# Rotated scan states summed on GpSimd ahead of the output product, in a two-layer S5, attention and expert trunk

**Profile.** How to read it: one execution, slowest core, us unless ns; L and a number is a source line. 1 busy time by engine, 2 the same in 40 slices (tenths; PEclk the granted TensorE clock), 3 DMA queues, 4 the chain that set the end, 5 groups by cost and what they waited for, 6 DMA issues and landing times.

```text
span 1355.1 us, 18227 instructions
## 1 busy us (share of the span) xinstructions
PE 1165.5 (86%) x7390; PEld 522.2 (39%) x7391; DVE 418.4 (31%) x840; ACT 181.1 (13%) x373; POOL 171.1 (13%) x186
## 2 busy tenths in 40 slices
PE   7999999988977877686799999999798767787687
PEld 5455555424322332232264555554243212332232
DVE  5799532311101110011087894332021001100011
ACT  1422412100000000000015124130000000000000
POOL 1756400000000000000035672000000000000000
PEclk9999999998988888899899999999999888887988
DMA  8433657799999999999963326759999999999997
GB/s 279 166 125 125 249 240 298 317 428 388 429 428 428 429 428 429 428 428 427 414 222 146 115 113 249 328 230 384 426 398 427 428 430 426 429 429 427 430 423 304
DMA packets 64935, 462.31 MB, mean 341 GB/s; under 512 B 20616, under 2 KB 20720, under 8 KB 38512
## 3 DMA queue, kind: packets, MB, share of 16 engines
q1 hardware_dynamic: 64096, 461.44, 82.3%
q10 hardware_dynamic: 784, 0.09, 0.0%
HBM read 460.47 MB, written 1.05 MB: 341 GB/s over the span
## 4 chain that ended last, share of the span: by engine, by line
PE 53%; DMA 33%; DVE 6%; SPq 4%; issue 2%; ACT 1%; DVEq 0%; ACTq 0%
DMA pool_all<-in_w_gate_up_dram 30%; PE ps L1045 16%; PE ps L814 8%; PE ps L1059 5%; PE ps L848 4%; PE ps L873 4%; DMA pool_all<-in_w_down_dram 3%; SPq L517 3%; PE ps L987 3%; PE ps L1010 2%; PE ps L693 2%; PE ps L829 2%; PE ps L712 1%; PE ps L727 1%; PE ps L784 1%
## 5 line engine op out<-in xcount | busy, mean ns | idle before, releaser
L1045 PE MATMUL ps<-pool_all 128*32 128x512 f32 (+1 forms) x2816 | 360.3, 671 | 126.4 <-DMA pool_all<-in_w_gate_up_dram 126.4
L1045 PEld LDWEIGHTS ps<-pool_all 128*32 128x32 f32 x2816 | 95.7, 122 | 383.8 <-issue 383.3
L1059 PE MATMUL ps<-pool_all 128*32 128x512 f32 (+1 forms) x1408 | 164.6, 621 | 24.8 <-DMA pool_all<-in_w_down_dram 18.7
L1803 DVE SCALAR_TENSOR_TENSOR pool_all<-pool_all,ps 128x512 f32<-128x512 f32 x22 | 15.1, 687 | 500.3 <-ACT pool_all L1365 500.3
L814 PE MATMUL ps<-pool_all,hT 128*128 128x512 f32 x256 | 114.3, 598 | 0.0
L1365 ACT ACTIVATE pool_all<-ps 128x512 f32<-128x512 f32 x22 | 13.1, 597 | 644.3 <-PE ps L1045 644.3
L987 PE MATMUL ps<-pool_all,hT 128*128 128x128 f32 x704 | 89.0, 287 | 10.7 <-issue 10.5
L987 PEld LDWEIGHTS ps<-pool_all,hT 128*128 128x128 f32 x704 | 84.5, 200 | 30.7 <-issue 30.7
L1059 PEld LDWEIGHTS ps<-pool_all 128*32 128x32 f32 x1408 | 45.9, 114 | 129.0 <-issue 127.6
L2059 POOL TENSOR_TENSOR pool_all<-pool_all 128x512 f32<-128x512 f32 x64 | 80.0, 1286 | 25.1 <-DVE pool_all L1598 20.8
L1010 PE MATMUL ps<-pool_all 128*128 128x512 f32 x176 | 81.4, 605 | 0.0
(11 more groups left out here) (252 smaller groups left out, 988.2 us busy)
## 6 DMA issues: line engine op xcount, KB each, us to landing
pool_all<-in_w_gate_up_dram SPq DMA_DIRECT2D x110, 2048.0 KB, 28.8
pool_all<-in_w_down_dram SPq DMA_DIRECT2D x58, 2048.0 KB, 26.8
pool_all<-in_w_in_dram SPq DMA_DIRECT2D x14, 2048.0 KB, 13.0
pool_all<-in_w_gate_up_dram SPq DMA_DIRECT2D x24, 1024.0 KB, 15.5
pool_all<-in_w_gate_up_dram SPq DMA_DIRECT2D x24, 512.0 KB, 13.4
pool_all<-in_w_glu_dram SPq DMA_DIRECT2D x4, 2048.0 KB, 10.1
pool_all<-in_w_out_dram SPq DMA_DIRECT2D x4, 2048.0 KB, 11.9
pool_all<-in_w_down_dram SPq DMA_DIRECT2D x6, 1024.0 KB, 20.0
```

The source lines that it names most:

```text
L1045: mm = pe.matmul(ps[r, half], xT[:, k, r], lane_cols(n, TRIO * h, k % 4, half), start=(k == 0), stop=(k == KC - 1), skip_group_check=True)
L1059: mm = pe.matmul(ps[r, 2 + half], ffT[:, c, r], lane_cols(n, 2 * TRIO, c, half), start=(c == 0), stop=(c == 3), skip_group_check=True)
```

**Old kernel.**

- time, median of 3 runs (range): 1356.83 us (1356.13 to 1358.35)
- time of the profiled execution: 1356.94 us
- its span: 1355.1 us
- mean granted clock of TensorE: 0.938
- PE (TensorE) busy: 1165.5 us, 86%
- DVE (VectorE) busy: 418.4 us, 31%
- ACT (ScalarE) busy: 181.1 us, 13%
- POOL (GpSimd) busy: 171.1 us, 13%
- DMA over the span: 462.31 MB, mean 341 GB/s

**Computes.**

```python
bu_re = jnp.einsum('bsgh,gph->bsgp', ug, bbar_re)
bu_im = jnp.einsum('bsgh,gph->bsgp', ug, bbar_im)
_, _, s_re, s_im = lax.associative_scan(_complex_linear_combine, (a_r, a_i, bu_re, bu_im), axis=1)
y = (jnp.einsum('bsgp,ghp->bsgh', s_re, c_re.astype(jnp.float32))
     - jnp.einsum('bsgp,ghp->bsgh', s_im, c_im.astype(jnp.float32))
     + d_skip.astype(jnp.float32).reshape(SSM_GROUPS, SSM_GROUP_CH) * ug)
z = jax.nn.gelu(y.reshape(bsz, seq, SSM_WIDTH)).astype(u.dtype)
val, gate = jnp.split(z @ w_glu, 2, axis=-1)
return val * jax.nn.sigmoid(gate)
```

**Modification.** GpSimd adds two operations per scan step: after its four products it forms `post[0] - post[1]` in place of the first part and `post[2] + post[3]` in place of the third. TensorE multiplies only these two, so a scan output is 16 matmuls, and only two variants of the output matrix are copied out of PSUM (one tensor_scalar less). TensorE waits for the sixth signal of a rotation, VectorE's next scan for the fourth, which tells that `wst` has been read.

```diff
--- before.py
+++ after.py
@@ -358,7 +358,7 @@
     scored, maxed, exped = signal("scored", 3), signal("maxed", 3), signal("exped", 16)
     p_turned, pT_ready, pv_done, o_ready = signal("p_turned", 3), signal("pT_ready", 6), signal("pv_done", 3), signal("o_ready", 3)
     o_turned, oT_ready = signal("o_turned"), signal("oT_ready", 2)
-    bu_done, scanned, rotated, carried = signal("bu_done", 8), signal("scanned", 8), signal("rotated", 32), signal("carried", 4)
+    bu_done, scanned, rotated, carried = signal("bu_done", 8), signal("scanned", 8), signal("rotated", 48), signal("carried", 4)
     saved, y_square = signal("saved", 4), signal("y_square", 16)
     y_done, y_ready, gelu_in, gelu_tanh, z_ready = (signal(n, 16 if n == "gelu_tanh" else 8) for n in ("y_done", "y_ready", "gelu_in", "gelu_tanh", "z_ready"))
     gate_mm, gate_out = signal("gate_mm", 6), signal("gate_out", 8)
@@ -371,7 +371,7 @@
     turn_ready, one_ready, turns_ready, tables_ready = signal("turn_ready"), signal("one_ready", 2), signal("turns_ready", 2), signal("tables_ready")
     sin_ready, half_ready = signal("sin_ready", 2), signal("half_ready", 2)
     f_ready, expanded = signal("f_ready"), signal("expanded", 4)
-    bt_mm, ct_mm, b_ready, c_ready = signal("bt_mm"), signal("ct_mm"), signal("b_ready", 4), signal("c_ready", 3)
+    bt_mm, ct_mm, b_ready, c_ready = signal("bt_mm"), signal("ct_mm"), signal("b_ready", 4), signal("c_ready", 2)
 
     logits_mm, group_max, group_exp, top_diff, top_exp = (signal(n, k) for n, k in (
         ("logits_mm", NT), ("group_max", 1), ("group_exp", 2), ("top_diff", 1), ("top_exp", 1)))
@@ -718,15 +718,15 @@
 
                 q = k % 4
                 if k == 0:
-                    pe.wait_ge(c_ready, at(c_ready, l, 3))
+                    pe.wait_ge(c_ready, at(c_ready, l, 2))
                 if 1 <= k < 7:
                     pe.wait_ge(y_ready, at(y_ready, l, k))
-                pe.wait_ge(rotated, at(rotated, l, 4 * (k + 1)))
-                for v in range(4):
+                pe.wait_ge(rotated, at(rotated, l, 6 * (k + 1)))
+                for r in range(2):
                     for j in range(4):
                         mm = pe.matmul(ps[32 * j:32 * j + 32, Y_BANK[k], 0:P],
-                                       c_lhs[:, (0, 1, 2, 2)[v], q, 32 * j:32 * j + 32], post[:, v, j],
-                                       start=(v == 0), stop=(v == 3), skip_group_check=True)
+                                       c_lhs[:, 2 * r, q, 32 * j:32 * j + 32], post[:, 2 * r, j],
+                                       start=(r == 0), stop=(r == 1), skip_group_check=True)
                 mm.then_inc(y_done, 1)
 
             def turn_heads(w):
@@ -1587,7 +1587,7 @@
                 ve.tensor_tensor(pre[:, 2], pre[:, 2], pre[:, 3], ALU.subtract).then_inc(dve_layer, 1)
                 ve.wait_ge(dve_layer, L.next())
                 if k > 0:
-                    ve.wait_ge(rotated, at(rotated, l, 4 * k))
+                    ve.wait_ge(rotated, at(rotated, l, 6 * k - 2))
                 if 0 < k <= 4:
                     ve.wait_ge(saved, at(saved, l, k))
                 if half:
@@ -1706,7 +1706,7 @@
             rope_k(0)
             rope_k(1)
             ve.wait_ge(ct_mm, at(ct_mm, l, 1))
-            for v, (b, sign) in enumerate(((2, 1.0), (2, -1.0), (3, -1.0))):
+            for v, b, sign in ((0, 2, 1.0), (2, 3, -1.0)):
                 ve.tensor_scalar(c_lhs[:, v].rearrange("p q s -> p (q s)"), ps[:, b], sign, None,
                                  ALU.mult).then_inc(c_ready, 1)
             scan(0)
@@ -2057,6 +2057,9 @@
                     pool.wait_ge(y_done, at(y_done, l, k))
                 for v, (table, r) in enumerate(((cosT, 0), (sinT, 1), (sinT, 0), (cosT, 1))):
                     pool.tensor_tensor(post[:, v], wst[:, r], table[:, tiles, 0:HALF], ALU.mult).then_inc(rotated, 1)
+                for v, op in ((0, ALU.subtract), (2, ALU.add)):
+                    pool.wait_ge(rotated, at(rotated, l, 6 * k + v + 2))
+                    pool.tensor_tensor(post[:, v], post[:, v], post[:, v + 1], op).then_inc(rotated, 1)
                 if half == 0:
 
                     cs, sn = (wide(table[:, tiles, HALF], 1, [2, 4]) for table in (cosT, sinT))
```

**After the run.** New time over old: 1.0161, so slower.

The changed kernel takes 1378.68 us (1377.62 to 1379.45) against 1356.48 us of the kernel before beside it: ratio 1.0161, 95% interval 1.0147 to 1.0175, 22 us slower. The profiled execution took 1379.45 us, its span is 1377.6 us. The forecast was 1364.2 us, 1357.5 to 1371.

A forecast was written before the change was run, and what follows sets the result against it. TensorE bounds the kernel before, GpSimd after: outputs slip, output 7 begins near 158.0 us instead of 153.83; less 0.5 us saved in it, 3.7 us per layer, 7.4 for two, gives 1364.2 us, range 1357.5 to 1371.

The forecast's parts named there:

- Direction: Whole kernel: slower, chance 0.86; same 0.07, faster 0.07.
- a GpSimd step of 8.4 us: GpSimd's serial loop for a rotation with carry: products, carry, gelu work and tanh wait, 8.4 us, 10.9 with the additions.
- TensorE's saving of 8 us: Scan outputs: 16 of 32 matmuls removed, about 0.5 us of 1.08 each, sixteen times, 8 us in all.
- 64 scan products: Listed with gate projection and scan input as the content of TensorE's repeating step of 9.17 us.
- 2.4 to 2.5 us per rotation: GpSimd's rotations: two added 512-column operations, 1.2 to 1.26 us each.
- GpSimd as the only bound: Scan steps: GpSimd takes over as the bound, 10.9 us a step against TensorE's 8.65.
- let GpSimd catch up: Ahead of output 5, head transposes give GpSimd time; output 7 then begins near 158.0 us instead of 153.83.
- The 0.6 us of the third copy: Ahead of the first scan: one of three copies goes, saving VectorE 0.6 us per layer; rotation 0 starts that much earlier.
- What follows is delayed in full: Behind each layer's front, expert loads included, everything starts 3.7 us later; two layers make 7.4 us.
- 0.8 us of slack: Slack in the rows for 2.4 us of added GpSimd work, so the faster case, 1349 us, got little chance.

The follow-up runs named there:

- six writes: Kernel before with six write-only GpSimd operations of 448 columns after each rotation's four products, holding its queue 3.12 us: 1374.65 us, ratio 1.0133.

**Why the prediction was wrong.**

The 22 us come with the two sums, about half of them by each of two causes. One is GpSimd's serial queue, which the forecast had. The other, which it left out, is that GpSimd operations and VectorE operations with two SBUF inputs hold each other up. Three variants, all with TensorE's 32 matmuls in an output, tell them apart. Write-only operations that held GpSimd's queue for 2.58 us after each rotation, about as long as the forecast took for the sums, cost 11.6 us (1368.38 against 1356.75). For 3.12 us, the length of a pair of sums beside VectorE's work, they cost 17.9 us (1374.65). The sums themselves hold it for 3.04 us and cost 23.2 us (1379.80 against 1356.62).

So 11.6 us are the queue with sums of undisturbed length; some 6 are the 0.5 us by which VectorE lengthens a pair of sums, and some 5 what the sums do beyond holding the queue. VectorE's scan lasted 5.30 us beside the sums and 3.29 beside the writes. In the first layer the last rotation starts 76.9 us behind the first one with sums and 73.4 with writes, and 2.5 of these 3.5 us lie in steps that waited for the scan. In the other steps GpSimd's carry, the operations that take the last column over to the second half, took 1.2 us with the scan still running beside it, where it took 0.9 behind the writes. The split is a difference between kernels and uncertain by about 3 us.

- **Direction: right; mechanism: right in part.** TensorE had no gap in these steps before, a GpSimd step of 8.4 us was to grow past TensorE's 9.17, and it did. From the second rotation to the fifth GpSimd's step, 11.1 to 11.4 us, was the bound. In the first step and from the fifth rotation on the bound was a cycle through GpSimd and VectorE that the forecast doesn't have.
- **TensorE's saving of 8 us: nearly right as a size, and lost.** An output takes 0.65 us instead of 1.08. Without the sums TensorE's step was 8.73 us instead of 9.17, which makes 7 us for sixteen outputs, and the kernel took 1351.13 us, 5.5 us less than before. With the sums, putting the 16 matmuls and the third copy back changed 1378.68 to 1379.80 us, within the uncertainty, for TensorE waited up to 2.32 us a step for GpSimd anyway. The step of 9.17 us that the forecast starts from holds 64 matmuls in all, of which 32 are the scan output; it names "64 scan products".
- **The term that was mis-sized: "2.4 to 2.5 us per rotation".** It holds only where VectorE does nothing with two SBUF inputs (2.50 us in the last step). Elsewhere it was 3.04 us; even with the scan kept away it was 2.93, as the first sum still met the end of VectorE's subtraction. GpSimd's step with carry became 11.1 us, not 10.9. The kernel before had the warning: that subtraction of 512 columns took 0.68 us ahead of the first rotation and 1.66 us beside one.
- **The step that failed: GpSimd as the only bound, with nothing for VectorE, and "let GpSimd catch up".** The steps count from 0. The output of step 4 was to begin at 128.4 us and that of step 7 near 158.0, after the head transposes had given slack. They began at 132.18 and 164.80: 3.8 us were lost by step 4, 3.0 more behind it. With the write-only operations of 2.58 us in place of the sums the same outputs began at 128.97 and 159.11. So the forecast's times for the queue were about right (that kernel lost 11.6 us where 7.4 were forecast, but with 32 matmuls in an output instead of 16), and what was missing is what the sums and VectorE do to each other: a layer's front was to end 3.7 us later and ended 11.3 and 11.0 later. The states have one buffer: a scan can't start before the four products have read it, nor the next rotation before the scan has ended. 5.06 us of products, 0.5 us of a delayed subtraction and 5.30 us of scan, with small gaps, made a cycle of 11.02 us in the last three steps, with no carry in it, and GpSimd waited 1.11 us in each for the scan. (In the second layer one of the three steps waited for ScalarE's tanh instead and took 11.15 us.) The same cycle made the first step 10.39 us. The forecast has no sum for VectorE at all, though the 5.05 us of its rotation come from rows with VectorE's work beside them; undisturbed, in the last step, four products take 4.60 us. VectorE also sets the end: the softmax behind the last scan started at 156.85 instead of 145.49 us.
- **The 0.6 us of the third copy: not seen.** Two copies took 1.28 us instead of 1.88 for three, but the stretch ahead of them ended that much later in this execution, and rotation 0 began at 80.00 us as before (79.99). Executions of kernels with the same code up to there differ by more than the 0.6 us: with two copies rotation 0 began at 80.00, 79.48 and 78.78 us. (The forecast calls the three copies negated; two of them are.)
- **What follows is delayed in full: right.** The fronts of the two layers end 11.3 and 11.0 us later, the span is 22.5 us longer.

The overlap of sums and scans is mostly apparent. A variant in which each scan waited for the sums, 2.43 us of standing idle in a step, took 1383.34 us, some 5 us more than the changed kernel for a wait of some 34 us in all; a scan without carry was back from 4.82 to 2.85 us. The Trainium skill, page "SBUF — State Buffer", section "Who interferes with whom", states that a VectorE instruction with two SBUF inputs contends with a GpSimd instruction that reads SBUF, "not with one that only writes it". The runs agree on both halves: a scan piece of 0.39 us lasted 1.37 to 1.42 us beside a sum, and at the median 0.46 us in the half with carry beside six writes, as before.

Still open: why the kernel without the sums gained 5.5 us where its outputs alone give 7, as those outputs lack a part and the experts get other rows. Open too is how the last 5 us divide between the scan and GpSimd's own operations beside it; no run lengthens the one without the other.

**What to carry to other kernels.**

Before work is moved to GpSimd, add up its whole serial step, waits for others included: here 0.8 us of slack stood against 3 us of new work, while its share of the span was 13%. Then ask which VectorE operations with two SBUF inputs run beside it: the new time belongs in VectorE's step too, and an operation that looks overlapped may just be taking turns. Where a buffer is single, add both engines' halves of the cycle; that sum is a bound beside each engine's own step. Here it was about 8.9 us before, hidden under TensorE's 9.17, and 11.02 after.

**What the runs showed of the hardware.**

- Two engines that exclude each other show it in single instructions: the first two of eight scan pieces last 1.37 and 1.42 us and end just behind a sum each, the rest 0.39. The mean of the eight (0.58 us) hides this.
- It goes both ways: a sum lasts 1.25 us with nothing beside it, 1.71 us where VectorE's subtraction is still running at its start, and 1.38 us behind the first piece of a scan. A median can hide this: where the scans waited for the sums it was 1.26 us, with the first sum of each pair ahead of a scan at 1.71.
- VectorE's four products with one input in PSUM and one in SBUF lasted 2.48 us with GpSimd's products beside them in the kernels before and after, and 2.47 us in the first step with none beside them; the subtraction with both inputs in SBUF went from 0.68 to 1.66 us.
- A GpSimd write of 448 columns took 0.47 us, a sum of 512 columns 1.25 us.
- After two waits of 2.32 us in the changed kernel the granted clock of TensorE was 0.84 from 121 to 132 us, where it is 1.00 before and behind, and a projection took 8.25 us instead of 7.13. It cost nothing, as TensorE still waited 0.93 us for the sums behind it.
